# Repeating gate rows over the partitions: transfers through DRAM in place of products of ones

**Profile.** How to read it: one execution, slowest core, us unless ns; L and a number is a source line. 1 busy time by engine, 2 the same in 40 slices (tenths; PEclk the granted TensorE clock), 3 DMA queues, 4 the chain that set the end, 5 groups by cost and what they waited for, 6 DMA issues and landing times.

```text
span 463.8 us, 5659 instructions; the slowest of 8 cores (454.5 to 463.8 us)
## 1 busy us (share of the span) xinstructions
PE 404.2 (87%) x2160; PEld 214.2 (46%) x2160; DVE 225.6 (49%) x572; ACT 146.2 (32%) x241; POOL 85.0 (18%) x110
## 2 busy tenths in 40 slices
PE   0546999899689978999896989999999599999994
PEld 0413758676566635776432354545344222332531
DVE  2599999995399966310232142222130404444721
ACT  4822054613440114452344233444120321110210
POOL 2582049935100002530320000000000000000000
PEclk9987999999989998999998899999999899999998
DMA  7999644959932458343499999998898469999700
GB/s 207 319 335 331 170 114 114 262 114 263 235 115 92 183 163 290 124 148 98 184 310 326 340 340 338 338 338 330 283 300 283 160 211 306 337 344 332 284 1 23
DMA packets 16714, 108.79 MB, mean 235 GB/s; under 512 B 2128, under 2 KB 2272, under 8 KB 4400
## 3 DMA queue, kind: packets, MB, share of 16 engines
q1 hardware_dynamic: 14560, 103.03, 67.6%
q0 software_dynamic: 1536, 4.48, 3.9%
q10 hardware_dynamic: 592, 0.94, 0.8%
HBM read 106.60 MB, written 1.57 MB: 233 GB/s over the span
## 4 chain that ended last, share of the span: by engine, by line
PE 60%; DMA 12%; POOL 4%; DVE 3%; issue 1%; ACT 1%; SPq 1%; ACTq 0%; DVEq 0%; POOLq 0%
PE bank L1438 57%; DMA h_hi<-panels 5%; DMA r_u<-u_dram 3%; DMA ring<-panels 2%; DMA u_dram<-r_u 2%; PE bank L1937 1%; POOL r_u L587 1%; POOL r_kv L569 1%; POOL r_kv L570 1%; PE bank L1538 1%; PE bank L1856 1%; SPq L504 1%; POOL r L574 1%; DVE ring_r L483 0%; POOL r L575 0%
## 5 line engine op out<-in xcount | busy, mean ns | idle before, releaser
L1438 PE MATMUL bank<-ring,r_s 128*128 128x512 f32 x96 | 45.5, 620 | 6.0 <-DMA ring<-panels 4.6
L1438 PE MATMUL bank<-h_hi_r,highs_r 128*128 128x512 f32 x80 | 33.6, 420 | 6.4 <-DVE h_lo_r L1092 5.2
L1438 PE MATMUL bank<-ring,r 128*64 128x512 f32 (+4 forms) x160 | 35.5, 559 | 0.0
L1399 DVE TENSOR_SCALAR r_s<-bank,cols_sb 128x64 f32<-128x64 f32 x44 | 12.1, 337 | 43.0 <-PE bank L1438 42.9
L1438 PEld LDWEIGHTS bank<-ring,r_s 128*128 128x128 f32 x96 | 18.0, 196 | 31.0 <-issue 23.0
L1438 PE MATMUL bank<-h_hi_r,ring_r 128*128 128x512 f32 x80 | 32.2, 403 | 0.0
L1438 PE MATMUL bank<-h_lo_r,highs_r 128*128 128x512 f32 x80 | 32.1, 401 | 0.0
L1438 PE MATMUL bank<-ring,cpad 128*32 128x512 f32 x168 | 22.6, 619 | 7.0 <-DMA ring<-panels 7.0
L1438 PE MATMUL bank<-highs_r,h_hi_r 128*128 128x512 f32 (+1 forms) x72 | 28.6, 398 | 0.0
L630 ACT ACTIVATE r<-bank 128x512 f32<-128x512 f32 (+1 forms) x28 | 15.6, 600 | 39.4 <-PE bank L1438 27.8
L1438 PE MATMUL bank<-highs_r,h_lo_r 128*128 128x512 f32 (+1 forms) x72 | 27.3, 379 | 0.0
(11 more groups left out here) (363 smaller groups left out, 753.4 us busy)
## 6 DMA issues: line engine op xcount, KB each, us to landing
ring<-panels SPq DMA_DIRECT2D x55, 1024.0 KB, 9.6
highs<-panels SPq DMA_DIRECT2D x10, 1024.0 KB, 13.7
h_hi<-panels SPq DMA_DIRECT2D x10, 1024.0 KB, 12.0
h_lo<-panels SPq DMA_DIRECT2D x10, 1024.0 KB, 11.3
r<-panels SPq DMA_DIRECT2D x8, 1024.0 KB, 10.9
r_kv<-panels SPq DMA_DIRECT2D x3, 1024.0 KB, 8.6
r<-x SPq DMA_DIRECT2D x4, 512.0 KB, 9.2
u_dram<-r_u POOLq DMA_DIRECT2D x1, 1024.0 KB, 9.1
```

The source lines that it names most:

```text
L1399: ts(cb[:, t % 2, r], turned(t)[:, b, s, 2:2 + OWN], col("conv_w", 2 * 2 * NF + ch), col("conv_b", ch), ALU.mult, ALU.add).then_inc(conv_0, 1)
L1438: ins = pe.matmul(dst, w, moving, start=start, stop=stop, **kw)
```

**Old kernel.**

| | us |
|---|---|
| median of 3 runs | 465.23 (464.45 to 465.41) |
| the profiled execution, own time | 465.87 |
| its span on the slowest core (7) | 463.8 |
| spans of the eight cores | 454.5 to 463.8 |
| TensorE busy | 404.2 (87%) |
| VectorE busy | 225.6 (49%) |
| ScalarE busy | 146.2 (32%) |
| GpSimd busy | 85.0 (18%) |

**Computes.**

```python
def rmsnorm(x, g):
    y = x * lax.rsqrt(jnp.mean(x * x, axis=-1, keepdims=True) + EPS)
    return y * g

def token_mixing(h, ...):
    ...
    branch = jnp.einsum('btie,ied->btid', ys, w_branch)        # 3 branches, 512 -> 1024
    merged = jnp.sum(gate * branch, axis=2)
    return merged @ w_out                                      # 1024 -> 1024

def reference(x, c, ...):
    shift, scale, gate = adaln(c, mix_mod_w[l], mix_mod_b[l])  # silu(c) @ w + b, split in 3
    h = rmsnorm(x, mix_pre_g[l]) * (1.0 + scale) + shift
    y = token_mixing(h, ...)
    x = x + gate * rmsnorm(y, mix_post_g[l])
    shift, scale, gate = adaln(c, ffn_mod_w[l], ffn_mod_b[l])
    h = rmsnorm(x, ffn_pre_g[l]) * (1.0 + scale) + shift
    y = conv_ffn(h, ffn_w_up[l], ffn_conv_w[l], ffn_conv_b[l], ffn_w_down[l])
    return x + gate * rmsnorm(y, ffn_post_g[l])
```

**Modification.** The products of ones and ScalarE's three copies are gone. GpSimd instead stores the four pieces of `grow` to a DRAM tensor of 4 x 512 as soon as they are ready, issues the load of the token window as before, waits for the stores, and issues four reads that repeat a DRAM row over 128 partitions (two of them, 256 KB each) or over 64 partitions (two, 128 KB each), straight into `rows` and `rows_2`. VectorE waits for all four before its first use of `rows`. The other lines of the diff only take the copies out of the counts of bank 7.

```diff
--- before.py
+++ after.py
@@ -145,7 +145,7 @@
                 ("branch5", 1), ("mT", 2), ("out", 2), ("h2T", 2)])
 SIDE = count_up([("iq", 1), ("lrik", 1), ("iw", 1), ("lagT", 1), ("lag", 1), ("w1", 8), ("dots", HI), ("state", 4), ("shift", L),
                  ("z", 2), ("y", 1), ("yt", 1), ("att", 2 * HA)])
-SLOW = count_up([("mod", 1)] + [(f"{name}{i}", 1) for i in range(FOLDS) for name in ("rows", "fold")] + [("pv", 1), ("gates", 3)])
+SLOW = count_up([("mod", 1)] + [(f"{name}{i}", 1) for i in range(FOLDS) for name in ("rows", "fold")] + [("pv", 1)])
 
 
 PE_SLABS = ([("u", 0, ACC["u"] + 3), ("k", 0, ACC["k"] + 3), ("v", 0, ACC["v"] + 3), ("q", 0, ACC["q"]),
@@ -204,6 +204,7 @@
     s5_c = arg("s5_c", [P, 2, GP, SP_])
     out = nc.dram_tensor("out", [OWN, D], F32, kind="ExternalOutput").ap()
     u_dram = nc.dram_tensor("u_dram", [SG, SP_, L, NM], F32, kind="Internal").ap()
+    grow_dram = nc.dram_tensor("grow_dram", [4, BW], F32, kind="Internal").ap()
     y_dram = nc.dram_tensor("y_dram", [SG, SP_, L, NMO], F32, kind="Internal").ap()
 
     ctx = ExitStack()
@@ -366,7 +367,7 @@
         o_copied, o_sum, o_root, o_ready = sem("o_copied"), sem("o_sum"), sem("o_root"), sem("o_ready")
         p_exp, p_ready = sem("p_exp"), sem("p_ready")
         ys_part, h2_first, h2_part = sem("ys_part"), sem("h2_first"), sem("h2_part")
-        grow_wide = sem("grow_wide")
+        grow_out, grow_wide = sem("grow_out"), sem("grow_wide")
         merge_t, merged_ready = sem("merge_t"), sem("merged_ready")
         y_sq, y_var, y_root = sem("y_sq"), sem("y_var"), sem("y_root")
         x1_ready, x1_moved, h2_norm = sem("x1_ready"), sem("x1_moved"), sem("h2_norm")
@@ -618,8 +619,16 @@
             pool.wait_ge(g_ready, NB)
             pool.dma_start(r_s5[:, 0:1024].rearrange("p (i n) -> p i n", i=2), rows_in).then_inc(rows_here, 16)
 
+            pool.wait_ge(grow_ready, 1)
+            for i in range(4):
+                pool.dma_start(grow_dram[i:i + 1, :], grow[32 * i:32 * i + 1, :]).then_inc(grow_out, 16)
             pool.wait_ge(pv_done, 1)
             pool.dma_start(xown, x[TILE:T, :]).then_inc(xown_here, 16)
+            pool.wait_ge(grow_out, 64)
+            for i in range(2):
+                pool.dma_start(rows[:, 0, BW * i:BW * i + BW], grow_dram[i:i + 1, :].broadcast_to([P, BW])).then_inc(grow_wide, 16)
+                pool.dma_start(rows_2[OWN * i:OWN * i + OWN, :], grow_dram[2 + i:3 + i, :].broadcast_to([OWN, BW])
+                               ).then_inc(grow_wide, 16)
 
 
         @block.scalar
@@ -884,9 +893,6 @@
             act.wait_ge(pv_done, 1)
             copy(ys[0].rearrange("p a t -> p (a t)"), slow[:, :], slow_out)
             ys_copy(1, ACC["ybT"], False)
-            for i in range(3):
-                act.wait_ge(grow_wide, i + 1)
-                copy(rows_2 if i == 2 else rows[:, 0, BW * i:BW * i + BW], slow[:, :], slow_out)
             for i in range(2):
                 acc_copy(ACC["mT"] + i, mT[:, 4 * i:4 * i + 4].rearrange("p a t -> p (a t)"))
 
@@ -1370,7 +1376,7 @@
                 tt_(ytmp[:, m], acc(n)[:, :], rows[:, 0, m], ALU.mult).then_inc(acc_out[n % 4], 1)
 
             dve.wait_ge(xown_here, 16)
-            slow_copied(dve, SLOW["gates"] + 1)
+            dve.wait_ge(grow_wide, 64)
             inverse_rms(32, 0, True)
             for c in range(2):
                 m = slice(BW * c, BW * c + BW)
@@ -1419,7 +1425,6 @@
                     conv(t)
                 if t:
                     gated_product(t - 1)
-            slow_copied(dve, SLOW["gates"] + 2)
             dve.wait_ge(x1_moved, 32)
             dve.wait_ge(down_used, NF // 2)
             dve.wait_ge(y_summed, 1)
@@ -1868,20 +1873,9 @@
                 for c in range(2):
                     tokens(ACC[f"branch{2 * at + c}"], PAN["branch"] + 2 * at, ys[i], NB, 2 * BW,
                            slice(BW * c, BW * c + BW), c == 1)
-                    g = 2 * at + c
-                    if g == 0:
+                    if at == c == 0:
                         acc_copied(pe, ACC["glu"])
                         turn(ACC["ybT"], yb_tok, NB)
-                    if g < 3:
-                        pe.wait_ge(grow_ready, 1)
-                        slow_copied(pe, SLOW["gates"] + g - 1)
-                    if g < 2:
-                        mm(slow[:, :], ones[32 * g:32 * g + 1, :], grow[32 * g:32 * g + 1, :], True, True, grow_wide)
-                    elif g == 2:
-                        for c2 in range(2):
-                            r = 32 * (2 + c2)
-                            mm(slow[OWN * c2:OWN * c2 + OWN, :], ones[r:r + 1, 0:OWN], grow[r:r + 1, :], True, True,
-                               grow_wide if c2 else None)
             for i in range(2):
                 pe.wait_ge(merged_ready, i + 1)
                 turn(ACC["mT"] + i, merged[:, BW * i:BW * i + BW], 4)
@@ -1945,7 +1939,7 @@
                     if u:
                         turn_step(2 * u - 2 + half)
 
-            slow_copied(pe, SLOW["gates"] + 2)
+            slow_copied(pe, SLOW["pv"])
             for j in range(NF // 2):
                 panel_here(pe, DOWN + j)
                 pe.wait_ge(ff_ready, min(2 * (j // 2) + 2, 11))
```

**Forecast.** The prediction took TensorE to bound the kernel where the change acts. Three product groups removed save 3.5 us and the transfers add nothing, so 465.2 - 3.5 = 461.7 us, with a range of 460.8 to 463.4 us.

**After the run.** New time over old: 0.9908, so faster.

The kernel after took 461.24 us in the median, beside 465.15 us for the kernel before measured along with it. The ratio is 0.9908, with a 95% interval of 0.9886 to 0.9931; that is 4.3 us less (3.2 to 5.3). The profiled execution took 459.82 us, with a span of 458.1 us on core 2, its slowest.

A forecast was written before the change was run, and what follows sets the result against it.

The forecast's parts named there:

- TensorE bounds this stage and pays for the products in full: Branch products: an unbroken TensorE piece of 20.88 us holds the three products of ones; removing them saves 3.5 us.
- One group costs 1.24 us, more than its own 1.12, read from the starts of its neighbours: Second product group: branch halves around it start 4.68 us apart, undisturbed output-projection halves 3.44, so it costs 1.24 us.
- The first group, behind transposes, may cost nearer 1.05 us: First product group in the branch stage: perhaps nearer 1.05 us; three groups at 1.24 would make 3.7, the sum is 3.5.
- ScalarE's three copies cost nothing: Branch stage: the three copies run on ScalarE beside the TensorE products, so they cost nothing.
- The transfers are off the path: Stores and repeated reads land before the first output half ends, about 348.7 us, so they add no time.
- The forecast delay of the panel loads by 2.6 us: The 768 KB of reads delay panel loads about 2.6 us at 297 GB/s; panels wanted next landed long before.
- The stores land in 5 to 9 us, the reads in about 12, the rows stand at about 335 to 340, with some 9 us in hand: GpSimd's transfers: rows ready at 315.0, stores 5 to 9 us, reads about 12; wanted at about 348.7.
- the read term: Four repeated reads, 768 KB together, want about 12 us, by the rate of the 512 KB window load's 8.1 us.
- The gain isn't given back in the FFN, since its loads move with TensorE: FFN after the branch stage: loads are issued when TensorE frees their slots, so nothing takes the 3.5 us back.

**Why the prediction was right.**

The main cause: TensorE lost three groups of products of ones that stood on the path that sets the end, and nothing gave the time back. The chain's piece through the branch stage went from 20.88 to 17.18 us, 3.70 us less. With these products alone put back, and the transfers kept, the kernel took 465.96 us beside 466.36 for the kernel before, ratio 0.999. The kernel after, on that chip, took 462.33 us, ratio 0.990.

- *TensorE bounds this stage and pays for the products in full*: right. The ratio came to 0.991, a gain of 4.3 us (3.2 to 5.3), where 3.5 was forecast, and 461.24 us where 461.7 was.
- *One group costs 1.24 us, more than its own 1.12, read from the starts of its neighbours*: right. The halves around the second group now start 3.43 us apart where it was 4.68, which is 1.25 us less; around the third it was 4.64, which is 1.21 us less. The edges of the product are part of its price here, and start-to-start distances contain them. The forecast speaks of halves of eight matmuls; they are eight records, of four matmuls, and its 3.44 us lies between two groups of eight records of the output projection, a half of which has two such groups. The price is not touched by this, since a branch half has eight records as well.
- *The first group, behind transposes, may cost nearer 1.05 us*: the term that was sized too low. The first two halves start 3.98 us apart where it was 5.12, so this group cost 1.14 us between their starts. The three distances give back 3.60 us (1.14 + 1.25 + 1.21), and the halves behind the third group another 0.09; with 3.7 us in all, the forecast of 3.5 us was short by 0.2 us.
- *ScalarE's three copies cost nothing*: right. The kernel that had the products but not these copies was as slow as the kernel before (465.96 against 466.36 us), and one that had the copies but neither products nor transfers was as fast as the kernel after (461.68 against 462.33 us).
- *The transfers are off the path*: right, and shown from both sides. Without products and without transfers the ratio was 0.991, against 0.990 with transfers. Held back by some 26 us, to the end of the first output half, the same reads cost 7.6 us. The forecast delay of the panel loads by 2.6 us was not felt: TensorE waits for no DMA from 305 us on, on any core.
- *The stores land in 5 to 9 us, the reads in about 12, the rows stand at about 335 to 340, with some 9 us in hand*: the conclusion held, with some luck in the sum. From the first store's issue to the first read's issue it took 7.8 us (312.0 to 319.8), as forecast; from there to the last landing 14.6 us (319.8 to 334.4), 2.6 us more than the term. The terms as forecast add up to 332 to 336 (315.0 + 5 to 9 + 12), and the range that was stated lay 3 to 4 us later without a term for it, which made up for the read term. On the clock of the kernel before, whose branch stage started 3.3 us later, the last row stood at 337.7. It stood 11.8 us ahead of its use (346.2 - 334.4).
- *The gain isn't given back in the FFN, since its loads move with TensorE*: right. The TensorE wait list of the kernel after from 310 us on has no wait for a panel. From the start of the first branch half to the end of the span, the mean of the eight cores was 145.9 us before and 142.4 us after, 3.5 us less; with the products put back it was 146.2.

The Trainium skill, in "DMA: Bandwidth & Descriptors", section "Anatomy of one DMA — SWDGE (gpsimd) path", fits a transfer from GpSimd as 2.0 us plus its bytes at 436 GB/s, an estimate of 2.6 us for 256 KB. This case's trace shows two to four times as much: 5.3 to 10.0 us for such a read and 5.6 us at least for a store of 2 KB (core 2 of the kernel after), in a stretch where, panel loads included, the DMA engines were 96% busy. The measurement decides.

What stays open: the measured gain is 0.6 us above the 3.7 us of the chain. The interval covers both, so no cause is claimed for the difference. The two profiled spans differ by more, 5.7 us (463.8 and 458.1). Of this, 3.3 us lie ahead of the first branch half, which starts at 318.28 us before and at 315.00 us after on the slowest core. On the mean of eight cores it starts at 314.2 us before and 312.3 us after, but also at 312.2 us with the products put back, where the time is that of the kernel before; so the earlier start is no part of the gain.

**What to carry to other kernels.**

A product of ones that repeats a row is thin but not cheap: with one row of weights it cost about 1.2 us here, where a full matmul of the same stage takes 0.86 us (two records at 0.43). On a path that TensorE bounds, a repeated read from DRAM was the better way, since the row was ready early. Price it by two numbers: the start-to-start distance of the neighbours with and without the product, and the time from the row's readiness to its first use (34.2 us here, 312.0 to 346.2), less the time that stores and reads take under load from the first issue to the last landing (22.4 us here). With the margin the move gained 4.3 us; with the reads issued at the moment of use it would have been a loss of 3.0 us (ratio 1.006).

**What the runs showed of the hardware.**

The 1.24 us of a product group is more than its two records at the pace of the stage (2 x 0.43). The timeline of the weight loads of the kernel before shows where the rest is:

```profile
327.03 0.29 PEld L1438 LDWEIGHTS bank<-grow,ones 1*128 1x128 f32 x2 [0.76 <-issue]
...
328.08 0.30 PEld L1438 LDWEIGHTS bank<-ring,r_s 128*128 128x128 f32 x2 [0.76 <-issue]
...
328.62 0.19 PEld L1438 LDWEIGHTS bank<-ring,r_s 128*128 128x128 f32 x1 [0.24 <-issue]
```

Between two loads of full shape (last line) the weight load stands idle for 0.24 us; on the way into the product with one row of weights, and on the way out of it, for 0.76 us. The load then starts together with its own matmul record (both at 327.03, both at 328.08) and not one record ahead, as within a piece of full shape (a load at 344.75, its matmul at 345.18 in the kernel after, core 2). The missing 0.38 us (1.24 - 0.86) comes with these two edges, 0.19 us each if they are alike, which is an estimate. The Trainium skill, in "TensorEngine Tiling (Array Packing)", section "Key Properties", says that a change of tiling mode makes TensorE drain. The idle time at both edges would be in line with it, but no row shows in which mode the product ran, and no run here kept the shape and changed the mode, so this cause isn't shown.

The granted clock behind the gated residual differs between the cores of one execution, and it is not the change's doing. TensorE idles for some 5.5 us there. The first piece of 96 matmul records behind it took 17.75 us on core 0 and 19.11 us on core 2 of the kernel before, 17.91 and 19.22 us on the same cores of the kernel after. In the view by stretches, the kernel before showed for the 9 us in which this piece begins, first on core 0, then on core 2 (TensorE, weight loads, VectorE, ScalarE, GpSimd, granted clock, DMA share, GB/s):

```profile
357.40:366.40 9.00, 9.00 (x49) 2.11 (x48) 0.96 (x5) 1.50 (x4) 0.00 (x0) 0.93 0.15 43
```

```profile
361.10:370.10 9.00, 9.00 (x41) 2.06 (x40) 0.92 (x5) 1.50 (x4) 0.00 (x0) 0.78 0.03 4
```

A mean of 0.93 or 0.78 is a mix of the two levels, 2.4 and 1.2 GHz. So 1.4 us between two cores says nothing of an edit, and spans are compared over all eight cores.
